# Prompt attention per head instead of in the latent space, page numbers read a stage earlier, two expert loads in halves

## The edit

Prompt attention no longer goes through the latent space. In the projection stage PE now also makes each head's keys from `w_kn` (8 products of 256 columns) and all heads' values from `w_uv` (4 of 512); SP loads these two weights first. A query tile `A.q` and a key tile `A.kk` hold, per head, 64 unrotated rows, 32 rotary rows and 32 cleared rows; odd heads have them in the other half of the partitions, by `head_rows` and a rolled `w_uq`. ScalarE copies the unrotated rows, VectorE rotates, GpSimd clears and fills in the shared rotary key. Only the samples' 64 columns are still multiplied by `w_uk`, once, after all heads (16 products of 64 columns), and VectorE copies them in the sample stage's order (`A.qs`). In the prompt stage a score block is then one product a head, of 128 or 256 columns, read from PSUM by the exponential, which takes the maximum as its bias and sums by itself, a head at a time. The values are products of 128 columns and 64 output rows, and the result goes straight to its place in `K.proj`. The value stage multiplies the samples' 64 columns alone.

SP reads the page numbers of pairs 0, 1 and 2 in the projection stage and only those of pair 3 in the prompt stage. In the experts, the first refill of gate/up weights (`AHEAD` is 3) is issued in two halves, the first as soon as PE has used row blocks 0 to 3; the last pair's gate/up and down weights come in halves too, and PE waits for each half separately.

```diff
+def head_rows(h):
+    a = NOPE * (h % 2)
+    b = NOPE - a
+    return slice(a, a + NOPE), slice(b, b + ROPE), slice(b + ROPE, b + 2 * ROPE)
 mla_project_stage, gpsimd
-            nc.gpsimd.memset(A.qr[ROPE:2 * ROPE], 0.0)
-            nc.gpsimd.memset(A.qr[2 * ROPE:P], 0.0).then_inc(s("qr_cleared"), 1)
+            for r in range(2):
+                pad = head_rows(r)[2]
+                nc.gpsimd.memset(heads(A.q, r)[pad], 0.0)
+                nc.gpsimd.memset(heads(A.kk[:, :, :], r)[pad], 0.0).then_inc(s("pads_cleared"), 1)
+            pool.wait_ge(s("krope_ready"), 1)
...
 mla_project_stage, sync
+            sp.dma_start(wkn[:, :, :], K.d["w_kn"][l].rearrange("p k h n -> p k (h n)")).then_inc(s("kn_loaded"), 16)
+            sp.dma_start(A.w_uv[:, :, :, :], K.d["w_uv"][l]).then_inc(s("uv_loaded"), 16)
             sp.dma_start(wuq[:, :, :], K.d["w_uq"][l]).then_inc(s("uq_loaded"), 16)
             sp.dma_start(wuk[:, :, :], K.d["w_uk"][l]).then_inc(s("uk_loaded"), 16)
+            A.pages = {0: page_numbers(K, sp, 0)}
...
-            F.load(sp, 5)
-            A.pages = {0: page_numbers(K, sp, 0)}
+            for pair, tiles in ((1, 1), (2, 4)):
+                F.load(sp, tiles)
+                A.pages[pair] = page_numbers(K, sp, pair)
 mla_project_stage, vector
+                if h == 1:
+                    dve.wait_ge(s("v_done"), 2)
+                    v.tensor_copy(A.v[:, :, :], K.ps[:, 4:6, :])
...
-                v.tensor_copy(qn[:, h % 2], head[0:NOPE]).then_inc(s("q_nope_copied"), 1)
...
+            dve.wait_ge(s("q_abs_done"), 1)
+            for r in range(2):
+                for c in range(2):
+                    v.tensor_copy(A.qs[:, c].rearrange("p b (q r t) -> p r b q t", r=2, t=TS)[:, r],
+                                  K.ps[:, 2 + r, :].rearrange("p (q c b t) -> p c b q t", q=4, c=2, t=TS)[:, c])
 mla_project_stage, scalar: four copies of K.ps[own, 2 + n] to A.kk before the heads, and
+                    a.copy(A.q[own, h], K.ps[own, h % 2, 0:T]).then_inc(s("q_nope_copied"), 1)
 mla_project_stage, tensor
+            for n in range(2):
+                for q in range(2):
+                    for k in range(2):
+                        mm = pe.matmul(K.ps[:, 2 + n, q * SEQ:(q + 1) * SEQ], wkn[:, k, (2 * n + q) * P:(2 * n + q + 1) * P],
+                                       C[:, 2 + k, 0:SEQ], start=(k == 0), stop=(k == 1))
+                mm.then_inc(s("k_nope_done"), 1)
             head(0)
+            for j in range(2):
+                for k in range(2):
+                    mm = pe.matmul(K.ps[:, 4 + j, :], C[:, 2 + k, j * P:(j + 1) * P],
+                                   A.w_uv[:, k].rearrange("p h v -> p (h v)"), start=(k == 0), stop=(k == 1))
+                mm.then_inc(s("v_done"), 1)
             for h in range(MH):
                 if h + 1 < MH:
                     head(h + 1)
+                    F.products(pe, 3)
...
+            for q in range(MH // 2):
+                for c in range(2):
+                    for r in range(2):
+                        own = head_rows(r)[0]
+                        mm = pe.matmul(K.ps[:, 2 + r, (2 * q + c) * NSAMP:(2 * q + c + 1) * NSAMP],
+                                       wuk[own, q, c * P:(c + 1) * P], A.q[own, 2 * q + r, SEQ:T], start=True, stop=True)
+            mm.then_inc(s("q_abs_done"), 1)
+            F.products(pe, 3)
 mla_prompt_stage
-            for pair in range(1, NB // 2):
-                A.pages[pair] = page_numbers(K, sp, pair)
+            A.pages[3] = page_numbers(K, sp, 3)
...
+                for h in range(4 * g, 4 * g + 4):
+                    mm = pe.matmul(scores(n, g)[:, h % 4, :], A.q[:, h, n * P:(n + 1) * P], A.kk[:, h, 0:(n + 1) * P],
+                                   start=True, stop=True)
...
+                for q in range(2):
                     for j in range(n + 1):
+                        for h in (4 * g + 2 * q, 4 * g + 2 * q + 1):
+                            mm = pe.matmul(K.ps[64 * (h % 2):64 * (h % 2) + 64, g, q * P:(q + 1) * P],
+                                           A.v[:, j, 64 * h:64 * h + 64], pT[:, j, h, :], start=(j == 0), stop=(j == n))
...
-            F.products(pe, 4)
+            F.products(pe, 2)
             score(0, 0)
             score(0, 1)
-            F.products(pe, 2)
             score(1, 0)
+            F.products(pe, 4)
             turn(0)
             turn(1)
...
+                for h in range(4):
+                    ins = nc.scalar.activation(p(n, g)[:, h, :], scores(n, g)[:, h, :], ACT.Exp, scale=ATT_SCALE,
+                                               bias=st[:, q, 1, h:h + 1], accum_out=st[:, q, 2, h:h + 1])
 experts_stage
+                if p == AHEAD:
+                    sp.wait_ge(s("gu_low"), 1)
+                else:
+                    sp.wait_ge(s("gu_done"), p - AHEAD + 1)
+                if p in IN_PARTS:
+                    for part in range(2):
+                        if p == AHEAD and part:
+                            sp.wait_ge(s("gu_done"), 1)
+                        for q, _, j, _ in experts(p):
+                            load_expert_part(K, sp, l, 2 * p + q, j, part, s(f"gu_part{part}"))
...
                 for k in range(KD):
+                    wait_for_gate_up(pe, p, k)
...
+                    if k == 3:
+                        mm.then_inc(s("gu_low"), 1)
```

More of the change, by code:

```diff
@@ L1515, in divide @@
                                 ).then_inc(s("pr_p"), 1)
-            for n in range(2):
-                less_maximum(n, 0)
-                less_maximum(n, 1)
-                divide(n, 0)
-                divide(n, 1)
+            maximum(0, 0)
+            maximum(0, 1)
+            divide(0, 0)
+            maximum(1, 0)
+            divide(0, 1)
+            maximum(1, 1)
+            divide(1, 0)
+            divide(1, 1)
         @block.scalar
@@ L1655, in value @@
                     for r in range(2):
-                        pe.matmul(out(r), pT[0:NSAMP, NPAGE, rows(r)], A.ckv[0:NSAMP, 2, :], start=True, stop=False)
+                        pe.matmul(out(r), pT[0:NSAMP, NPAGE, rows(r)], A.ckv[:, :], start=True, stop=False)
                 for j in range(HALF):
@@ L2107, in experts, with wait_for_gate_up, wait_for_down @@
             return [(q, slice(q * CAP, (q + 1) * CAP), (2 * p + q) % SLOTS, 16 * ((2 * p + q) // SLOTS + 1)) for q in range(2)]
+        IN_PARTS = (AHEAD, PAIRS - 1)
+        def wait_for_gate_up(pe, p, k):
+            if p in IN_PARTS:
+                if k % 4 == 0:
+                    pe.wait_ge(s(f"gu_part{k // 4}"), 32 * (IN_PARTS.index(p) + 1))
+            elif k == 0:
+                for _, _, j, count in experts(p):
+                    pe.wait_ge(s(f"gu_loaded{j}"), count - (16 if p > AHEAD and j < 2 else 0))
+        def wait_for_down(pe, p, half):
+            if p == PAIRS - 1:
+                pe.wait_ge(s(f"down_part{half}"), 32)
+            elif half == 0:
+                for _, _, j, count in experts(p):
+                    pe.wait_ge(s(f"down_loaded{j}"), count)
         @block.sync
@@ L2186, in _ @@
                     pe.wait_ge(s(f"xf_ready{half}"), p + 1)
-                for _, _, j, count in experts(p):
-                    pe.wait_ge(s(f"gu_loaded{j}"), count)
                 if p:
@@ L2208, in _ @@
                 pe.wait_ge(s("hf_ready"), p + 1)
-                for _, _, j, count in experts(p):
-                    pe.wait_ge(s(f"down_loaded{j}"), count)
                 if p:
@@ L2214, in _ @@
                 for half in range(2):
+                    wait_for_down(pe, p, half)
                     for f in range(2):
```

217 lines of the change are left out of this document (104 added, 113 removed).

## The program it belongs to

```python
q = (rmsnorm(qd) @ w_uq).reshape(bsz, T, 8, 64 + 32)
q_nope, q_rope = q[..., :64], apply_rope(q[..., 64:], cos, sin)
c_kv, k_rope = rmsnorm(kvd), apply_rope(krr, cos, sin)          # 256 and 32 wide
q_abs = einsum('bthn,rhn->bthr', q_nope, w_ukv[..., :64])
s = (q_abs @ keys_c.T + q_rope @ keys_r.T) * 96 ** -0.5         # causal
o_lat = softmax(s) @ keys_c
y_c = einsum('bthr,rhv->bthv', o_lat, w_ukv[..., 64:])
...
out = sum over experts of (silu(x @ w_gate) * (x @ w_up)) @ w_down, weighted
```

## The kernel as it stood

| | |
|---|---|
| median of 3 runs | 1953.64 us (1949.38 to 1954.18) |
| the profiled run | 1952.67 us, of which the profile's span is 1950.9 |
| PE busy | 1776.3 us, 91% of the span |
| DVE, ACT, POOL busy | 750.5, 373.6, 84.2 us |
| mean granted TensorE clock | 0.959 of full speed |
| DMA | 434.76 MB, 223 GB/s on average |
| HBM | 427.48 MB read, 28.84 MB written |

### Profiler output for the unedited kernel

How to read it: one execution, slowest core, us unless ns; L and a number is a source line. 1 busy time by engine, 2 the same in 40 slices (tenths; PEclk the granted TensorE clock), 3 DMA queues, 4 the chain that set the end, 5 groups by cost and what they waited for, 6 DMA issues and landing times. The chain is left out here.

```text
span 1950.9 us, 22527 instructions
## 1 busy us (share of the span) xinstructions
PE 1776.3 (91%) x8506; PEld 1072.8 (55%) x8506; DVE 750.5 (38%) x1553; ACT 373.6 (19%) x583; POOL 84.2 (4%) x89
## 2 busy tenths in 40 slices
PE   5999999998899989998699999999999998899884
PEld 2666667656557654433266666675565665543332
DVE  2162256666333242211226123665653342332114
ACT  1023112233220031110111312221421202111101
POOL 0000000000000001111000000000000000111110
PEclk7999999998999999999899999998999998999998
DMA  8566423433386858999555653324137672499992
GB/s 319 192 205 230 151 65 113 144 117 103 107 277 232 353 202 352 422 420 423 213 206 191 237 166 106 131 69 157 62 114 242 221 318 113 169 423 423 423 417 84
DMA packets 107293, 434.76 MB, mean 223 GB/s; under 512 B 19426, under 2 KB 54530, under 8 KB 80050
## 3 DMA queue, kind: packets, MB, share of 16 engines
q1 hardware_dynamic: 84978, 406.99, 55.5%
q10 hardware_dynamic: 12992, 15.81, 2.4%
q0 software_dynamic: 9216, 10.51, 1.6%
HBM read 427.48 MB, written 28.84 MB: 234 GB/s over the span
## 5 line engine op out<-in xcount | busy, mean ns | idle before, releaser
L381 PE MATMUL ps<-s_proj_and_h,w_in_tiles 128*128 128x320 f32 x1280 | 353.3, 437 | 6.9 <-DVE s_proj_and_h L241 6.9
L187 PE MATMUL ps<-s_proj_and_h,w_in_tiles 128*128 128x320 f32 x960 | 294.6, 456 | 18.9 <-PEq L1399 8.7
L381 PEld LDWEIGHTS ps<-s_proj_and_h,w_in_tiles 128*128 128x128 f32 x1280 | 242.9, 191 | 122.0 <-issue 24.2
L2193 PE MATMUL ps<-s_proj_and_h,t_ex_xf 128*64 128x512 f32 x1024 | 235.3, 613 | 26.7 <-DMA s_proj_and_h<-w_gate_up 24.9
L187 PEld LDWEIGHTS ps<-s_proj_and_h,w_in_tiles 128*128 128x128 f32 x960 | 186.9, 200 | 105.7 <-issue 44.2
L2193 PEld LDWEIGHTS ps<-s_proj_and_h,t_ex_xf 128*64 128x64 f32 x1024 | 80.6, 141 | 177.0 <-issue 174.9
L1879 PE MATMUL ps<-s_proj_and_h,w_merge 128*128 128x320 f32 x512 | 138.3, 433 | 3.8 <-PEq L1775 3.8
L1879 PEld LDWEIGHTS ps<-s_proj_and_h,w_merge 128*128 128x128 f32 x512 | 97.1, 190 | 45.1 <-DMA w_merge<-w_branch 2.4
L2217 PE MATMUL ps<-w_down_slots,t_ex_hf 128*64 128x512 f32 x512 | 116.9, 598 | 2.5 <-DVE t_ex_hf L2264 1.0
L2262 DVE TENSOR_TENSOR t_ex_hid<-t_ex_hid,ps 128x256 f32<-128x256 f32 x32 | 13.5, 421 | 239.6 <-ACT t_ex_hid L2288 239.6
L1884 PE MATMUL ps<-s_proj_and_h,w_merge 128*128 128x320 f32 x256 | 71.3, 433 | 2.6 <-issue 2.6
(11 more groups left out here) (463 smaller groups left out, 2050.8 us busy)
## 6 DMA issues: line engine op xcount, KB each, us to landing
s_proj_and_h<-w_gate_up SPq DMA_DIRECT2D x64, 2048.0 KB, 22.1
w_in_tiles<-w_in SPq DMA_DIRECT2D x140, 512.0 KB, 3.6
w_down_slots<-w_down SPq DMA_DIRECT2D x64, 1024.0 KB, 22.4
w_mod_panels<-w_mod SPq DMA_DIRECT2D x32, 1024.0 KB, 7.9
page_keys<-pages_k SPq DMA_DIRECT2D x128, 144.0 KB, 3.2
w_merge<-w_branch SPq DMA_DIRECT2D x16, 1024.0 KB, 5.1
s_proj_and_h<-w_mod SPq DMA_DIRECT2D x8, 1024.0 KB, 16.0
page_values<-pages_v SPq DMA_DIRECT2D x64, 128.0 KB, 2.6
```

Source lines behind the costliest of these rows:

```text
L187: mm = pe.matmul(K.ps[:, self.BANKS[i % 2], 0:T], self.win[:, j, k, :], K.h[:, k, :], start=(k == 0), stop=(k == KD - 1))
L381: mm = pe.matmul(K.ps[:, n % BANKS, 0:T], win[:, j, k, :], K.h[:, k, :], start=(k == 0), stop=(k == KD - 1))
L2193: mm = pe.matmul(K.ps[rows, GU, :], xf[:, k, rows], K.gate_up[:, j, k, :], start=(k == 0), stop=(k == KD - 1))
```

## Measured

Run time went down by 2.8%.

The kernel after takes 1897.87 us in the median (1894.32 to 1904.53, four runs), the kernel before 1953.91 beside it: ratio 0.972, 95% interval 0.969 to 0.976. Forecast was 1900, range 1888 to 1917. Two later sets of runs of the same kernel gave medians of 1898.73 (0.970, 0.967 to 0.973) and 1900.54 (0.973, 0.968 to 0.977).

A forecast was written before the change was run, and what follows sets the result against it. SP's page-number reads were taken to end the prompt stage, with PE work close behind. Prompt, projection, sample and value terms, 2 x (17.3 + 4.3 + 1.1 + 0), plus experts 8.4 give 53.8 us saved: 1900 us, range 1888 to 1917.

The forecast's parts named there:

- Prompt stage: Prompt attention: fewer PE products and only one pair's page reads left save 17.3 us a layer, bounds 12 and 18.
- The two tie: Prompt stage's end: the engines' chain ends at 27 us, SP's reads at 27.3; 27.7 taken.
- Projection stage: Projection stage: VectorE ends it at 464.3, stage end 464.6 instead of 468.95; 4.3 us saved a layer, bounds 1.5 and 6.
- Sample stage: Sample stage's start: first eight records run slow after idle; 1.1 us saved a layer, bounds 0 and 2.3.
- PE's idle shrinks to between 1.3 and 3: Start of the sample stage: PE's idle of 3.88 us was to shrink to between 1.3 and 3.
- Value stage and merge: Value stage and the merge's start: gain and loss taken as 0, bounds 1.5 us either way.
- The two prices: Value stage and merge: merge starts earlier, 1.4 us gained; idle over 3 us before it costs 1.5 if records run slow.
- Experts: Experts: earlier first refill and halved last pair save 2.6 us in layer 0, 5.8 in layer 1; bounds 3.5 and 12.2.
- A: Rival: prompt stage meets the lower clock, a stage 8 to 9 us longer, 1917 us in all; chance 0.15.
- B: Rival: refill keeps all 3.5 us, projection stage follows PE (6 saved), plus clock and panel gains: 1887 us; chance 0.08.
- C: Rival: half of the 26.6 us behind SP's last prompt-stage transfer are not reads and stay: 1909 us; chance 0.04.
- D: Rival: clock falls in the prompt stage, stays at 1.2 GHz through the sample stage: 1960 us or more; chance 0.015.

The follow-up runs named there:

- e1: Kernel before with one part alone: SyncE reads the page numbers of pairs 0, 1 and 2 in the projection stage; 1948.37 us, ratio 0.998.
- e2: Kernel after with all page reads but pair 0's put back in the prompt stage; 1931.89 us, ratio to before 0.990.
- e6: Kernel after with the copies of values and absorbed queries moved from VectorE to ScalarE in the projection stage; 1892.30 us, ratio to before 0.967.
- r1: Kernel after, unchanged, run again; 1898.73 us.
- r2: Kernel after, unchanged, run again on the same chip as e8; 1900.54 us.
- e3: Kernel before with the new experts' stage and its two helper functions alone; 1943.35 us, ratio 0.995.
- e5: Kernel after plus unread TensorE products: six ending the projection stage, three ending the prompt stage, five around the value stage; 1888.57 us, ratio to before 0.967.
- e8: Kernel after with both VectorE copies on ScalarE, pair 3's reads split 12 and 4, e5's unread products without the first six; 1884.19 us, ratio to before 0.964.
- e9: Kernel after plus only six unread TensorE products at the end of the projection stage; 1900.52 us, ratio to before 0.971.
- e7: Kernel after without the early first refill, the last pair still in two parts; 1906.02 us, ratio to before 0.975.

## Afterwards

### Why the prediction came out right

**Prompt stage** (17.3 forecast, 17.0 and 17.0 measured). The step held by its own working: SyncE ends the stage, a read costs 0.555 us (e1 and e2 move 32 reads and get 16.1 us of waiting and 17.4 / 17.2 us of stage). The rest of the walk was roughly right for partly wrong reasons: an exponential of 128 columns takes 0.34 in sequence, not 0.40; PE stands 1.14 us before turn(1), not 2.5; and the chain ends at 26.3 us, where 27 was forecast. Without the slow start it ends at 24.4 (e6). "The two tie" was wrong by 1 to 2 us, in the direction that does no harm.

**Projection stage** (4.3 forecast with an upper bound of 6; 6.5 and 6.2 measured). The mechanism is as forecast: VectorE ends it, its first rotary operation is 26.8 us into the stage (26.7 forecast), the slow stall behind the copy of tile 22 is gone, the reads are covered. The stall at tile 25 that the lower bound named came, 1.30 us, and cost nothing. The term that failed is VectorE's time from there, 31.0 us for 33.3: I added 1.1 for waiting for the square root and 1.0 for gaps, and VectorE has neither, and the four query copies cost 1.42 for 1.8. The upper bound was set without asking what happens if every wait of VectorE vanishes. PE's new query products took 1.94, near the 1.5.

**Sample stage** (1.1 forecast). 2.7 and 0.6 measured in the one pair of executions, but r1 and r2 took 61.5 and 61.7 in layer 0 where the profiled one took 58.2, and the eight first records there 4.61 instead of 2.39 us. Over three executions the kernel after averages 60.2, the kernel before and e3 60.0. No gain is shown. The step "PE's idle shrinks to between 1.3 and 3" failed by a little: it was 2.39 to 3.24, and five of the six starts in three executions, behind 2.59 us and more, ran slow.

**Value stage and merge** (0 forecast). -2.5 for the stage; the merge waits 3.8 us for its panel and then runs 1.5 us slow, +2.6. The two prices are as forecast, the clock's shown by e5.

**Experts** (2.6 and 5.8 forecast; 4.2 and 4.3 measured, sum 8.4 and 8.5). The sum is right, the division is not (e3, the same edit on the kernel before, gave 3.5 / 4.5). The last pair gives 2.0 / 4.2 (1.0 / 4.2 forecast), the early request some 2 / 0.4 (1.6 each). The step that failed is that the last pair's low clock, 1.7 us, would be gained and no other pair's change: in layer 1 it moved to the pair before, in layer 0 that pair had been slow (8.51 us) and in the profiled execution no longer was (7.09).

**What I had not forecast.** The stretch behind the experts is 2.3 us longer in layer 0 and 1.0 in layer 1, and 0.6 us more were lost between value stage and experts. In layer 0 this is no chance of one execution: it took 29.7 to 30.4 us in three executions with the old attention, 32.2 to 32.7 in eight with the new one, and 28.9 and 29.1 in e5 and e8. From SyncE's request for the rows to the first product that needs them pass 5.5 us in the kernel before (5.4 in e3), 7.2, 6.9 and 6.6 in three executions of the kernel after, 6.8 in e9, 5.1 in e5 and e8. e9 speaks against six more products ahead of it on PE's queue as the cause, and e3 against the experts' part. Which difference between e5 and e9 does it stays open. With the 3.6 us of chance ahead of the attention the two roughly cancel in the profiled execution, which is why its sum (58.3) lies so near the forecast of 53.8 plus the projection stage's surplus of 4.1. That the medians lie within 2.2 us of 1900 is luck in part: this surplus stands against the sample stage's 2.2 us, which didn't come, and what was lost behind the experts.

**Rivals.** A (low clock in the prompt stage) came in part: 28 records slow, and it cost nothing that shows, since SyncE hid it (e9). B's projection stage came, its other terms did not. C is excluded by e1; its price in the prediction was too low, since it left out the 4.4 us of the reads that remain: the stage would end at 36.1, and 1917 or more follow. D is excluded by the granted clock, 0.90 in the stage and 1.00 in the sample stage behind it.

The Trainium skill's page TensorE: Matmul & The Clock Gate ("A second HAM failure mode: psum-queue depth-cycling") would have the clock swing behind short idle times between groups. Behind the idle times of 1.14, 0.22 and 0.90 us inside the kernel after's prompt stage no group is slow, so its trace does not bear it out here. Behind 2.00 us at the same place e5 has slow records in both layers and e9 in layer 1 (four filler records in 2.34, 2.34 and 1.97, where 1.24 is usual), while e9's layer 0 has none.

### What to carry to other kernels

When a stage has two lines of work of nearly equal length on different engines, cost both before taking away either: here 19 us less PE work was worth nothing without 18 us less of SyncE's reads, and the reads alone under 2 us in that stage. Look for the queue that arrives last at the stage's barrier, and count its scalar reads, which no row shows, from the gap between its last transfer and the next stage. When an engine's waits all vanish, take its gapless sum as the bound of the gain.

### What the runs showed of the hardware

- **Register reads on SyncE cost 0.555 us each**: 48 in 26.6 us in the kernel before, 16 in 8.8 to 8.9 in the kernel after. e1 and e2 bear out what the gap had given.
- **What the idle time costs next.** At the start of the sample stage, eight filler records took 2.39 us behind idle times of 0.57, 0.72, 0.93, 1.56, 2.39 and 2.65 us; 3.66, 3.93, 3.25, 4.61, 4.61 and 4.08 behind 2.59, 2.83, 2.97, 3.10, 3.11 and 3.24; and 4.61 behind 3.88 and 4.79 (no start behind more than 2.65 us was at full rate in any run). The same code meets either side from one execution to the next. Elsewhere the idle time alone does not tell: at the start of the prompt stage in layer 1 of the kernel before they were slow behind 2.16 (3.78 us), and at the start of the projection stage twelve records took 3.50 us behind 2.12 (e9, layer 0) and 4.90 behind 1.96 (e7, layer 1).
- **The clock makes most of the spread.** The same code's sample stage in layer 0 took 58.2 and 61.5 us in two executions (the kernel after and r1); 2.2 of the 3.3 us are its first eight records, 1.0 a longer wait for keys. The untouched stretch ahead of layer 1's attention took 370.6 to 371.1 us in ten executions and 366.9 and 367.1 in two (e5, e3); in the kernel before and the kernel after the granted clock of its last 20 us was about 0.75, in those two 1.00. In e1 it took 369.0.
